# Mixed attention with sign-turned scores, GpSimd multiplying the probabilities, and filler matmuls at two norms of the first block

## The edit

The mask step now writes the negative of the scaled scores, with a positive fill where a key is masked, and takes their minimum, which is the negative of the maximum; the exponential reads with scale -1 and that value as bias. The separate negation is gone. In the long batches without a sink ScalarE waits for the masks themselves and no longer for `max_ready`. VectorE computes only the factors (reciprocals, times the gate where there is one); GpSimd multiplies the probabilities by them, in an order set against its own work: batches 0 to 3, the query rotation, 4 and 5, the copy of the rotated keys, 6 to 19. The sinks' exponential has a semaphore of its own. `last_norm_phase` issues twelve filler matmuls on TensorE, and `back_phase` seven after its last projection; their results are not read.

```diff
@@ -769,6 +769,10 @@
         ss, ms, y, t = (k.stat[:, i, 0:MT] for i in range(4))
         junk, _ = k.at(0, 2, D)
         with k.engines(ph) as block:
+            @block.tensor
+            def _(pe):
+                k.keep_busy(pe, 7, 12)
+
             @block.scalar
             def _(act):
                 act.activation(junk[:, 0, :], k.x[:, 0, :], ACT.Square, accum_out=ss[:, 0:1]).then_inc(ph.sem("squares_summed"), 1)
@@ -832,7 +836,7 @@
 
                 select(k.band[:], ALU.is_gt, NEG, 0, [[1, 2 * P]], -1)
 
-                select(k.cmp_mask[:], ALU.is_ge, NEG, -31, [[P, MT], [-16, N_CMP]], 1)
+                select(k.cmp_mask[:], ALU.is_ge, -NEG, -31, [[P, MT], [-16, N_CMP]], 1)
                 select(k.row_valid[:], ALU.is_ge, 0.0, -31, [[P, MT]], 1)
                 select(k.upper[:], ALU.is_ge, 0.0, 0, [[1, P]], -1)
                 select(k.upper_add[:], ALU.is_ge, NEG, 0, [[1, P]], -1)
@@ -1121,7 +1125,7 @@
                                    pair.rearrange("p a b -> p (a b)"), ACT.Sigmoid).then_inc(free, 1)
 
 
-LOWEST = -3.0e38
+HIGHEST = 3.0e38
 
 
 class Batch:
@@ -1164,6 +1168,12 @@
         def out_ps(b):
             return k.ps[:, 6, 0:T]
 
+        def own_max(bt):
+            return bt.n_keys < P or bt.sink is not None
+
+        def sinks_before(b):
+            return sum(1 for bt in batches[:b] if bt.sink is not None)
+
         def up_bank(i):
             return shared if i < 5 else spare
 
@@ -1183,9 +1193,19 @@
                 link = Chain(pool, ph.sem("pool_chain"))
                 pool.memset(z.hid[HD // 2:HD], 0.0).then_inc(ph.sem("hidden_padded"), 1)
                 pool.wait_ge(ph.sem("hidden_padded"), 1)
+
+                def scale(first, end):
+                    for b in range(first, end):
+                        n_keys = batches[b].n_keys
+                        p = probs[:, b % 3, :, 0:n_keys]
+                        pool.wait_ge(ph.sem("factors_ready"), b + 1)
+                        pool.tensor_tensor(p, p, bc(sums[:, b, :].unsqueeze(2), [P, 4, n_keys]), ALU.mult).then_inc(ph.sem("probs_scaled"), 1)
+                        pool.wait_ge(ph.sem("probs_scaled"), b + 1)
+
                 kpe = z.small[:, :, 0:32].unsqueeze(2)
                 rotate(pool, link, kpe, z.kpr.unsqueeze(2), cos, sin, z.t3[:, :, 0:1], z.t4[:, :, 0:1]).then_inc(ph.sem("kpe_rotated"), 1)
                 pool.wait_ge(ph.sem("kpe_rotated"), 1)
+                scale(0, 4)
                 pool.wait_ge(ph.sem("up_copied"), 3)
                 x1, x2 = z.qC[:, :, :, HD:HD + 16], z.qC[:, :, :, HD + 16:96]
                 shape = [P, MT, 8, 16]
@@ -1197,15 +1217,18 @@
                 link.note(pool.tensor_tensor(x1, x1, z.t4, ALU.subtract))
                 link(pool.tensor_tensor(x2, x2, z.t3, ALU.add))
                 pool.sem_inc(ph.sem("queries_rotated"), 1)
+                scale(4, 6)
                 pool.wait_ge(ph.sem("hidden_done"), 1)
                 pool.tensor_copy(z.kC[:, :, :, HD:96], bc(z.kpr.unsqueeze(2), [P, MT, 8, 32])).then_inc(ph.sem("keys_roped"), 1)
+                pool.wait_ge(ph.sem("keys_roped"), 1)
+                scale(6, nb)
 
             @block.tensor
             def _(pe):
                 def scores(b):
                     bt = batches[b]
                     if b >= 2:
-                        pe.wait_ge(ph.sem("scores_masked"), b - 1)
+                        pe.wait_ge(ph.sem("scores_masked"), 4 * (b - 1))
                     if b == 12:
                         pe.wait_ge(ph.sem("compressed_copied"), 1)
                     if b == 16:
@@ -1366,39 +1389,32 @@
                     s, p = scores_ps(b)[:, :, 0:bt.n_keys], probs[:, b % 3, :, 0:bt.n_keys]
                     if bt.n_keys >= P:
                         for h in range(4):
-                            ins = dve.tensor_tensor_reduce(p[:, h, :], s[:, h, :], bt.mask, bt.scale, LOWEST, ALU.add, ALU.max,
-                                                           nmax[:, b, h:h + 1])
-                            if h < 3:
-                                link.note(ins)
-                        ins.then_inc(ph.sem("scores_masked"), 1)
-                        link.sync()
-                        dve.wait_ge(ph.sem("scores_masked"), b + 1)
+                            dve.tensor_tensor_reduce(p[:, h, :], s[:, h, :], bt.mask, -bt.scale, HIGHEST, ALU.add, ALU.min,
+                                                     nmax[:, b, h:h + 1]).then_inc(ph.sem("scores_masked"), 1)
                     else:
-                        dve.scalar_tensor_tensor(out=p, in0=s, scalar=bt.scale, in1=bc(bt.mask.unsqueeze(1), [P, 4, bt.n_keys]),
-                                                 op0=ALU.mult, op1=ALU.add).then_inc(ph.sem("scores_masked"), 1)
-                        dve.wait_ge(ph.sem("scores_masked"), b + 1)
-                        link(dve.tensor_reduce(nmax[:, b, :], p, AX, ALU.max))
+                        dve.scalar_tensor_tensor(out=p, in0=s, scalar=-bt.scale, in1=bc(bt.mask.unsqueeze(1), [P, 4, bt.n_keys]),
+                                                 op0=ALU.mult, op1=ALU.add).then_inc(ph.sem("scores_masked"), 4)
+                        dve.wait_ge(ph.sem("scores_masked"), 4 * b + 4)
+                        dve.tensor_reduce(nmax[:, b, :], p, AX, ALU.min).then_inc(ph.sem("max_ready"), 1)
                     if bt.sink is not None:
-                        link(dve.tensor_tensor(bt.per_group(nmax[:, b, :]), bt.per_group(nmax[:, b, :]), bt.sink, ALU.max))
-                    negated = dve.tensor_scalar(nmax[:, b, :], nmax[:, b, :], -1.0, None, ALU.mult)
-                    if bt.sink is None:
-                        negated.then_inc(ph.sem("max_ready"), 1)
-                    else:
-                        link(negated)
-                        dve.tensor_tensor(bt.per_group(k.stat[:, 7, 4 * (b % 16):4 * (b % 16) + 4]), bt.per_group(nmax[:, b, :]), bt.sink, ALU.add
+                        dve.wait_ge(ph.sem("scores_masked"), 4 * b + 4)
+                        least = bt.per_group(nmax[:, b, :])
+                        link(dve.scalar_tensor_tensor(out=least, in0=bt.sink, scalar=-1.0, in1=least, op0=ALU.mult, op1=ALU.min))
+                        dve.tensor_tensor(bt.per_group(k.stat[:, 7, 4 * (b % 16):4 * (b % 16) + 4]), least, bt.sink, ALU.add
                                           ).then_inc(ph.sem("max_ready"), 1)
 
-                def scale(b):
+                def factors(b):
                     bt = batches[b]
-                    dve.wait_ge(ph.sem("probs_exp"), b + 1)
+                    dve.wait_ge(ph.sem("probs_exp"), 4 * b + 4)
                     s = sums[:, b, :]
                     if bt.sink is not None:
+                        dve.wait_ge(ph.sem("sinks_exp"), sinks_before(b) + 1)
                         link(dve.tensor_tensor(s, s, nmax[:, b, :], ALU.add))
-                    link(dve.reciprocal(s, s))
-                    if bt.coef is not None:
-                        link(dve.tensor_tensor(bt.per_group(s), bt.per_group(s), bt.coef, ALU.mult))
-                    p = probs[:, b % 3, :, 0:bt.n_keys]
-                    dve.tensor_tensor(p, p, bc(s.unsqueeze(2), [P, 4, bt.n_keys]), ALU.mult).then_inc(ph.sem("probs_scaled"), 1)
+                    if bt.coef is None:
+                        dve.reciprocal(s, s).then_inc(ph.sem("factors_ready"), 1)
+                    else:
+                        link(dve.reciprocal(s, s))
+                        dve.tensor_tensor(bt.per_group(s), bt.per_group(s), bt.coef, ALU.mult).then_inc(ph.sem("factors_ready"), 1)
 
                 def out(b):
                     bt = batches[b]
@@ -1458,7 +1474,7 @@
                 mask(0)
                 mask(1)
                 for b in range(nb):
-                    scale(b)
+                    factors(b)
                     if b >= 2:
                         out(b - 2)
                     if 17 <= b <= 18:
@@ -1490,14 +1506,17 @@
 
                 def exps(b):
                     bt = batches[b]
-                    act.wait_ge(ph.sem("max_ready"), b + 1)
+                    if own_max(bt):
+                        act.wait_ge(ph.sem("max_ready"), sum(own_max(o) for o in batches[:b + 1]))
+                    else:
+                        act.wait_ge(ph.sem("scores_masked"), 4 * b + 4)
                     for h in range(4):
                         p = probs[:, b % 3, h, 0:bt.n_keys]
-                        link.note(act.activation(p, p, ACT.Exp, bias=nmax[:, b, h:h + 1], accum_out=sums[:, b, h:h + 1]))
-                    link.sync()
+                        act.activation(p, p, ACT.Exp, scale=-1.0, bias=nmax[:, b, h:h + 1], accum_out=sums[:, b, h:h + 1]
+                                       ).then_inc(ph.sem("probs_exp"), 1)
                     if bt.sink is not None:
-                        link(act.activation(nmax[:, b, :], k.stat[:, 7, 4 * (b % 16):4 * (b % 16) + 4], ACT.Exp))
-                    act.sem_inc(ph.sem("probs_exp"), 1)
```

(3 more changed lines are left out.)

## What the kernel has to compute

```python
def masked_softmax(scores, mask):
    p = jax.nn.softmax(jnp.where(mask, scores, NEG_INF), axis=-1)
    return jnp.where(mask, p, 0.0)

def hybrid_layer(x, p_i, ...):
    h = rmsnorm(x, mix_norm)
    z = h @ w_in
    ...
    o_a = nsa_attention(...)        # gate0 * compressed + gate1 * selected + gate2 * window
    o_b = swa_sink_attention(...)   # band of 128 keys, a sink in each softmax
    o_c = mla_attention(...)
    g = jax.nn.sigmoid(h @ w_branch_gate)
    g_a, g_b, g_c = jnp.split(g, 3, axis=-1)
    merged = g_a * (o_a @ w_branch_a) + g_b * (o_b @ w_branch_b) + g_c * (o_c @ w_branch_c)
    x = x + merged @ w_out
    h2 = rmsnorm(x, ffn_norm)
    x = x + (jax.nn.silu(h2 @ w_ffn_gate) * (h2 @ w_ffn_up)) @ w_ffn_down
    gate = jax.nn.sigmoid(rmsnorm(x, ple_norm) @ w_ple_gate)
    return x + gate * (p_i @ w_ple_proj)

def first_block(x, ...):
    for i in range(DEPTH):          # DEPTH = 2
        x = hybrid_layer(x, ...)
    return rmsnorm(x, final_norm)
```

## Where the time went without the edit

| | |
|---|---|
| median of 3 runs | 3003.05 us (3001.97 to 3003.45) |
| profiled execution | 3002.14 us, span 3000.3 us |
| mean granted TensorE clock | 0.942 |
| TensorE matmul busy | 2561.6 us (85%) |
| VectorE busy | 2111.1 us (70%) |
| ScalarE busy | 1089.7 us (36%) |
| GpSimd busy | 611.4 us (20%) |
| the two attention phases | about 150 to 235 us and 655 to 739 us |
| the closing norm of the first stack | about 1017.9 to 1023.1 us |

### Its profile

How to read it: one execution, slowest core, us unless ns; L and a number is a source line. 1 busy time by engine, 2 the same in 40 slices (tenths; PEclk the granted TensorE clock), 3 DMA queues, 4 the chain that set the end, 5 groups by cost and what they waited for, 6 DMA issues and landing times. The chain is left out here.

```text
span 3000.3 us, 35366 instructions
## 1 busy us (share of the span) xinstructions
PE 2561.6 (85%) x12980; PEld 1862.4 (62%) x12980; DVE 2111.1 (70%) x4123; ACT 1089.7 (36%) x1985; POOL 611.4 (20%) x575
## 2 busy tenths in 40 slices
PE   8999999998999899999877667678999887666666
PEld 7968997886998797797542222227788553222222
DVE  6477655658765684646888888866664799888876
ACT  4374444447444574444121111114654222111111
POOL 0000000000000000001445444440000354444442
PEclk9999999999999999999998888889999998888888
DMA  6523554451455343245999999996433999999997
GB/s 259 176 98 144 183 185 171 169 182 58 180 189 183 146 145 120 108 163 230 406 425 426 426 426 427 426 427 257 154 127 135 372 423 424 426 426 427 427 426 308
DMA packets 112493, 810.80 MB, mean 270 GB/s; under 512 B 12736, under 2 KB 12736, under 8 KB 14272
## 3 DMA queue, kind: packets, MB, share of 16 engines
q0 software_dynamic: 73728, 536.90, 42.6%
q1 hardware_dynamic: 38592, 271.63, 24.7%
HBM read 807.44 MB, written 1.05 MB: 269 GB/s over the span
## 5 line engine op out<-in xcount | busy, mean ns | idle before, releaser
L3553 PE MATMUL ps<-arena 128*128 128x512 f32 x912 | 524.4, 726 | 238.5 <-ACT arena L3449 238.5
L167 DVE TENSOR_TENSOR ring_low<-ring,parts 128x2048 fp32r<-128x2048 f32 x214 | 487.8, 2291 | 303.4 <-ACT parts L161 300.1
L488 PE MATMUL ps<-parts,parts 128*128 128x256 f32 x2528 | 569.6, 283 | 2.5 <-PEq L401 1.7
L3553 PEld LDWEIGHTS ps<-arena 128*128 128x128 f32 x912 | 202.6, 232 | 547.6 <-ACT arena L3449 320.3
L488 PE MATMUL ps<-parts,ring_low 128*128 128x256 f32 x1824 | 511.8, 281 | 0.0
L161 ACT ACTIVATE parts<-ring 128x2048 fp32r<-128x2048 f32 x214 | 406.6, 1913 | 273.3 <-PE ps L496 106.4
L496 PE MATMUL ps<-parts,parts 128*128 128x512 f32 x1344 | 440.3, 397 | 5.6 <-DVE ring_low L167 3.5
L3276 POOL DMA_INDIRECT arena<-in_experts,stage_index x276 | 322.0, 1167 | 528.5 <-PE ps L3553 235.5
L488 PEld LDWEIGHTS ps<-parts,parts 128*128 128x128 f32 x2528 | 427.3, 188 | 3.8 <-issue 2.1
L3553 PE MATMUL ps<-ring,arena 128*128 128x512 f32 x616 | 317.6, 653 | 102.7 <-ACT arena L3449 102.5
L3324 DVE CUSTOM_DVE_ANT_0 arena<-arena 128x1024 f32<-128x1024 f32 x276 | 333.7, 1227 | 95.1 <-DMA arena<-in_experts,stage_index 92.5
(11 more groups left out here) (516 smaller groups left out, 2915.5 us busy)
## 6 DMA issues: line engine op xcount, KB each, us to landing
ring<-in_stream SPq DMA_DIRECT2D x249, 1024.0 KB, 4.8
arena<-in_experts,stage_index POOLq DMA_INDIRECT x276, 23.0
ring<-in_experts,stage_index POOLq DMA_INDIRECT x236, 24.6
gain_row<-in_gain_rows SPq DMA_DIRECT2D x4, 512.0 KB, 5.8
arena<-in_mem SPq DMA_DIRECT2D x2, 1024.0 KB, 4.7
arena<-in_stream SPq DMA_DIRECT2D x2, 1024.0 KB, 8.4
par<-in_params SPq DMA_DIRECT2D x4, 386.0 KB, 4.5
x<-in_x SPq DMA_DIRECT2D x1, 1024.0 KB, 5.0
```

Source lines behind the costliest of these rows:

```text
L167: dve.tensor_tensor(k.ring_low[v % SLOTS], whole, self.high_of(v).bitcast(F32), ALU.subtract).then_inc(self.ph.sem("chunk_split"), 1)
L488: last = pe.matmul(self.ps[:, 2 * pair + f // 2, (f % 2) * T:(f % 2 + 1) * T], w[:, f * P:(f + 1) * P], x[:, k, :], start=(k == 0 and i == ...
L3553: last = pe.matmul(k.ps[:, bank + n, :], diag[:, s % ROWS, :], rows[row_of[s]][:, D + n * BLK:D + (n + 1) * BLK], start=(s % SLOTS_PER_TOK ...
```

## A guess before measuring

VectorE bounds the long batches, then a loop through GpSimd. Per layer 2.4 + 1.5 - 1.5 - 1 + 0.5, about +2; two layers +4, fillers -2, sum +2: 3005 us, range 2996 to 3011.

## Timing with the edit

Run time stayed within half a per cent, up by 0.23%.

The changed kernel takes 3009.39 us (median of 20 runs, 3002.68 to 3015.65), the kernel before 3002.86 us on the same chips (20 runs, 2999.07 to 3008.36): a ratio of 1.0023, 95% interval 1.0016 to 1.0030, so 6.5 us slower (5 to 9). The profiled execution is one of the longest, 3015.62 us with a span of 3013.8 us; its TensorE clock stood at 0.941 of full speed on average.

The account below looks back on a forecast made before the run.

Parts of the forecast that it names:

- the gain of the freer VectorE: Attention phases: scaling, negation and some waits leave VectorE, about 3.9 us a long batch becoming 2.5; 1.5 and 1 us back.
- the gain of 1.5 us in the long batches (6 to 11): Long batches of 256 keys: 3.6 instead of about 3.9 us each, 0.3 us back for each of about five.
- 1 us in the compressed ones (12 to 15): Compressed batches of the attention: perhaps 1 us a layer given back by the relieved VectorE.
- The prediction's loop: Long batches: exponentials 2.1, factors 0.5, GpSimd 2.4, turn 1.1, copy 1.0 set the pace, 7.2 us for two batches.
- The product of batch 4: GpSimd's scaling of batch 4 waits for the query rotation and ends about 2.4 us late, on TensorE's path.
- Batches 5 and 6: Attention, behind batch 4: longer latency in these two batches adds 0.5 us a layer.
- the end of the phase: Last product stands bare between exponentials and turn; with the one before, 1.5 us more a layer on GpSimd.
- Fillers: Where TensorE is idle, they hold the clock: about 1.5 us back at 1020 to 1025 us, 0.5 at the layer boundary.
- the forecast 1.5: At 1020 to 1025 us, granted clock 0.50: holding the clock with fillers returns about 1.5 us.
- the layer boundary: Between the two layers: holding the clock with fillers returns 0.5 us.
- The rival in the prediction: Late batches catch up; freer VectorE shortens fourteen batches a layer by 0.3 us: 2995 us; over 0.2% faster had chance 0.22.

## Looking back

### Why the prediction was right in its range and wrong in its middle

The prediction was 3005 us, +2 us, with 2996 to 3011 as its range and 0.53 on a change within 0.2%. Measured were 3009.39 us and +6.5 us, inside the range and just past 0.2% (a ratio of 1.0023, with an interval from 1.0016 that leaves both sides open). It said that GpSimd's slower product and its order would cost a little more than a freer VectorE gives, and that the fillers would give 2 us back. The direction of each cost held; the gain of the freer VectorE did not. That the time still fell into the range is in part luck: a gain that never came was made up by costs that came out smaller. (A turn is the matmul with the identity that transposes a batch's probabilities; full clock is a granted clock of 1.00. The times at full clock are those of the second layer.)

**Main cause of the measured outcome: moving the product of the probabilities to GpSimd.** With the rest of the change kept and only the product put back on VectorE, the kernel took 2993.8 us, 0.9969 of before, against 1.0023 for the whole change; that is 16 us, 15.6 by medians. The attention phase of the second layer took 87.89 us at full clock with the product on GpSimd (without the new fillers), and 82.88 with it on VectorE, a short low stretch at its end included, so about 5.0 us a layer or 10 of the 16. The other 5 to 6 us were not separated; the profiled executions, 21.8 us apart, show the low clock in the phases and behind them. Turn by turn the 5 us build up as 0.5 by the first batches, 1.4 at batch 4, 0.8 by batch 6, 1.3 from there to batch 11 and 0.8 to batch 16. The other two parts of the change are gains. The fillers alone took 3.1 us off (2998.79 beside 3001.92), though the places where the fillers act show only 1.2 of it, and the turned sign with the freer waits another 5.0 (2993.80 beside 2998.79).

**Step that failed: the gain of 1.5 us in the long batches (6 to 11) and of 1 us in the compressed ones (12 to 15), per layer.** The prediction took VectorE to set the pace there, and to be relieved; it was (17.02 us busy became 11.35 of 20). It then took the next limit to be a loop through exponentials, factors, product, turn and copy, and found 3.6 us a batch instead of 3.9. At full clock nothing was gained: between the turns of batches 6 and 11 the kernel lost 0.5 us, and between 11 and 16 another 0.3. The loss in the long batches fell at two of them, 8 and 10; at batch 7 the expected gain was there (the turn came 3.47 us behind the one before it, not 3.92), and at 9 and 11 the distance was the old one. The wait that stood at 8 and 10 runs through program order. In VectorE's program the factors of a batch stand behind the masks of the next one, and those wait for TensorE's scores. In TensorE's program the scores of the next batch stand there behind other work, the compression (batch 8) and a piece of `key_up` of 1.98 us (batch 10). Another piece of `key_up` stands before the scores of batch 8, but moving those ahead of it left the turn of batch 7 where it was. At batch 10 of the second layer the last exponential began at 711.43 us, the reciprocals at 714.83, GpSimd's product at 715.34 and the turn at 717.29. Issuing the scores of batches 8 to 11 earlier, ahead of the value step and of that other work, moved all turns behind them 1.1 us forward in each layer. The prediction's loop had neither the masks nor this work of TensorE in it. With the product on VectorE the same order stood, and the stretch from batch 6 to 11 took 19.1 us instead of 19.9 before and 20.4 with GpSimd; with GpSimd and the scores issued earlier it took 19.2. So it is this wait together with the slower product behind it that cost: either one taken away gives most of it back.

In the compressed batches the distance from turn 12 to turn 16 grew from 12.7 to 13.3 us (11 to 12 shrank by 0.2). The product is small there, 0.29 us on GpSimd beside 0.22 on VectorE, so that the handover to a third engine is likely most of it; no run tests that.

**Steps that held, with other sizes.** The product of batch 4 had to wait behind the query rotation on GpSimd, as forecast. It cost 1.4 us at the turn of batch 4 (+1.57 against +0.15 at batch 3) instead of 2.4. GpSimd took 1.04 us for it, not 1.3, and the rotation took 4.4 us instead of the 4.9 of before, where one of its instructions ran beside VectorE's product. And the turn of before was not right behind VectorE's product, as the prediction had it: the product ended at 174.22, but TensorE was at `key_up` and turned at 174.82 us:

```profile
173.00 1.98 PE L1285 MATMUL ps<-ring,hT 128*128 128x512 f32 x4
...
174.82 0.60 PE L1228 MATMUL ps<-ident,arena 128*128 128x128 f32 x4
```

So the first 0.6 us of the delay cost nothing. Putting that one product between two products of the rotation gave 1.45 us a layer back at full clock, and the kernel fell to 1.0008 of before. Batches 5 and 6 added 0.8 us (0.5 forecast), and the end of the phase 0.5 (1.5 forecast), since the product of 128x1024 took 1.89 us, not 2.4. In sum 3.65 us a layer at full clock (87.89 beside 84.24), 7.3 for both layers, where +4 was forecast. The excess is the missing gain: where 2.5 us a layer were to come back, 0.8 were lost, partly covered by the costs that came out smaller.

**Fillers: right in direction and about in size.** Forecast were 2 us; alone they gave 3.1 by medians (0.3 to 5.7 by the interval), and within the new attention 4.5 by ratios (1.0038 without them, 1.0023 with). In the profiled executions the granted clock before the second stack was 1.00 instead of 0.50, the fillers already there took 2.83 us instead of 4.75, and the first turns of that phase came 3.3 us after its start instead of 4.6. Since the phase began 0.26 us later, 0.9 to 1.0 us of the forecast 1.5 are left there. At the layer boundary, where 0.5 was forecast, the fillers alone gave 0.3, and within the new attention 1.7 (11.71 us from the last matmul of one layer to the first of the next projection, 13.38 without them). So the traces show 1.2 us of the 3.1, and 2.7 of the 4.5; the rest was not located and may be noise.

**Not forecast: the clock inside the attention.** The sparser phases, in which TensorE idled 2.05 us for GpSimd before the turn of batch 18, were followed in the profiled execution by a stretch at the low clock from 234 to about 248 us, well into the dense matmuls of the back phase. Before, a shorter one of 3.4 us stood there. In the first layer of the change the clock was also low from about 179.7 to 182.4 us, and the turn of batch 5 came 1.7 us later than in the second layer; no other new-attention run with GpSimd shows that stretch. The two phases grew by 12.4 us in that execution, 5.1 more than the 7.3 at full clock. The median run loses less: 7.3 less the 3.1 to 4.5 of the fillers leaves 2.8 to 4.2 of the measured 6.5, so some 2 to 4 us remain for the clock, by subtraction; with only the 1.2 to 2.7 us that the traces show of the fillers, it is 0.4 to 2. The measured 6.5 has itself an interval of 5 to 9. With thirteen more filler calls in the last batches no low stretch was left in either phase of its profiled execution, yet the kernel took 3007.45 us; those fillers lengthen each phase by 1.2 us at full clock. That the low clock costs something is shown (the last phase took 89.85 us with it and 87.89 without); its share in the median run is only estimated by that subtraction.

**The rival in the prediction,** that later batches catch the first delay up at GpSimd's own pace and the kernel ends at 2995 us, did not happen. The delay of batch 4 was still there at the end of the phase, and it vanished from the end when it was removed at its source.

### What to carry to other kernels

Relieving the engine that sets the pace pays only down to the next wait. In this pipeline that wait was in the program order of the relieved engine itself (the factors behind the next batch's masks) and of the engine that it waits for (the scores behind a piece of other work), so look at what its next instruction waits for before counting the freed time as gain. Work moved to a slower engine adds its longer duration to the chain it lies in, and it inherits that engine's own queue. When several small changes go in together, time them apart: here two were gains of about 3 and 5 us, hidden under a third that cost 15 to 16.

### What the runs showed of the hardware

- GpSimd multiplied the probabilities by a factor that repeats along each row faster than the slope of its rotation products let expect. It took 1.04 us for 128x512 and 1.89 for 128x1024, that is 1.66 ns an element, against 2.14 ns between 128x32 (0.25) and 128x256 (0.73). The ratio to VectorE's 1.22 us is 1.55. The Trainium skill, page "GPSIMD Engine Reference", section "Elementwise — side-by-side cycle accounting", gives 1.96 for an addition of two tensors of 2048 elements; this product stays below that, and no run here shows that case itself.
- Where VectorE and GpSimd each read two operands from SBUF at once, the one that started second took longer. Beside a GpSimd product that was already running VectorE's subtraction of 128x1024 took 2.03, 2.49 and 2.89 us instead of 1.22, while GpSimd kept its 1.04 or 1.89:

```profile
232.45 1.04 POOL L1202 TENSOR_TENSOR arena<-arena,hT 128x512 f32<-128x512 f32 x1 [2.69 <-DVE hT L1414]
...
232.54 2.03 DVE L1470 TENSOR_TENSOR ring_low<-ring,parts 128x1024 fp32r<-128x1024 f32 x1
...
739.18 1.89 POOL L1202 TENSOR_TENSOR arena<-arena,hT 128x1024 f32<-128x1024 f32 x1 [1.19 <-DVE hT L1414]
...
739.66 2.49 DVE L1470 TENSOR_TENSOR ring_low<-ring,parts 128x1024 fp32r<-128x1024 f32 x1
...
748.07 1.89 POOL L1202 TENSOR_TENSOR arena<-arena,hT 128x1024 f32<-128x1024 f32 x1 [2.31 <-DVE hT L1414]
...
748.15 2.89 DVE L1464 TENSOR_TENSOR parts<-arena,parts 128x1024 fp32r<-128x1024 f32 x1
```

  In all three the subtraction ended 1.08 us after GpSimd's product, so by these rows it hardly moved until that had ended. Before, VectorE's product started first (173.53, 0.69 us), and GpSimd's fifth rotation instruction, started at 173.55, took 1.26 us instead of 0.73. The Trainium skill names this contention for VectorE instructions with two SBUF inputs ("GPSIMD Engine Reference", section "Key points"); the traces agree. The masks, which read one operand from PSUM, kept their 0.42 us beside GpSimd.
- Within one kernel the time goes with the granted clock: of the 20 runs of the change the six below 3005 us had a mean granted clock of 0.944 to 0.948, the seven above 3013 us one of 0.941 to 0.943. The spread was 13 us over these 20 runs and 3.5 us over 11 with the new fillers and the attention of before; but it was also 6.7 us over 11 of the kernel with more fillers, whose profiled phases have no low stretch, so the low clock at those places is not shown to be all of it.
